# Six convolution taps moved from chunk 10 to chunks 11 and 12, and one copy of k behind the sigmoids

**Profiler page.** How to read it: one execution, slowest core, us unless ns; L and a number is a source line. 1 busy time by engine, 2 the same in 40 slices (tenths; PEclk the granted TensorE clock), 3 DMA queues, 4 the chain that set the end, 5 groups by cost and what they waited for, 6 DMA issues and landing times.

```text
span 1759.8 us, 22599 instructions
## 1 busy us (share of the span) xinstructions
PE 1719.5 (98%) x7871; PEld 1274.9 (72%) x7871; DVE 1530.6 (87%) x1274; ACT 1060.8 (60%) x814; POOL 181.3 (10%) x180
## 2 busy tenths in 40 slices
PE   7999989999999999999999999999999999999977
PEld 6888878878886777777777777777777777777646
DVE  4999988957577999999999999999999999999875
ACT  5222222245266777777777777777777777777544
POOL 1000000000001111211121112111211111111100
PEclk9999999999999999999999999999999999999979
DMA  5333322223387999999999999999999999999461
GB/s 179 96 96 96 96 84 61 77 67 97 132 326 298 362 371 367 373 368 375 364 368 373 371 363 377 371 368 363 372 375 366 359 375 368 365 371 372 181 244 48
DMA packets 110614, 485.39 MB, mean 276 GB/s; under 512 B 11443, under 2 KB 20619, under 8 KB 77232
## 3 DMA queue, kind: packets, MB, share of 16 engines
q1 hardware_dynamic: 102240, 464.88, 71.0%
q0 software_dynamic: 8208, 19.99, 3.6%
q10 hardware_dynamic: 128, 0.03, 0.0%
HBM read 476.71 MB, written 16.78 MB: 280 GB/s over the span
## 4 chain that ended last, share of the span: by engine, by line
PE 95%; DVE 2%; DMA 1%; ACT 1%; issue 0%; ACTq 0%; DVEq 0%; SPq 0%
PE banks L839 35%; PE banks L555 22%; PE banks L861 20%; PE banks L844 5%; PE banks L943 2%; PE banks L831 2%; PE banks L762 1%; PE banks L822 1%; PE banks L813 1%; DVE cv L1450 1%; PE banks L918 1%; PE banks L773 1%; PE banks L679 0%; DMA b_raw<-in_b_gu 0%; PE banks L638 0%
## 5 line engine op out<-in xcount | busy, mean ns | idle before, releaser
L1757 DVE TENSOR_TENSOR lo<-wslot,hi 128x2048 fp32r<-128x2048 f32 x253 | 567.7, 2282 | 28.1 <-ACT hi L1155 28.1
L1155 ACT CAST hi<-wslot 128x2048 fp32r<-128x2048 f32 x252 | 482.1, 1913 | 163.6 <-PE banks L839 111.7
L1762 DVE TENSOR_TENSOR lo<-wslot,hi 128x2048 fp32r<-128x2048 f32 x128 | 292.9, 2289 | 47.1 <-ACT hi L1164 47.1
L1164 ACT CAST hi<-wslot 128x2048 fp32r<-128x2048 f32 x128 | 244.8, 1915 | 110.4 <-PE banks L839 79.6
L839 PE MATMUL banks<-hi,xT_lo 128*96 128x512 f32 x896 | 243.1, 393 | 0.0
L839 PE MATMUL banks<-hi,xT_hi 128*96 128x512 f32 x896 | 243.0, 393 | 0.0
L839 PE MATMUL banks<-lo,xT_hi 128*96 128x512 f32 x896 | 242.9, 392 | 0.0
L989 ACT CAST whi<-raw 128x1024 fp32r<-128x1024 f32 x80 | 83.9, 1053 | 260.4 <-DMA raw<-in_w_in 200.0
L839 PEld LDWEIGHTS banks<-lo,xT_hi 128*96 128x96 f32 x896 | 144.6, 161 | 62.2
L839 PEld LDWEIGHTS banks<-hi,xT_lo 128*96 128x96 f32 x896 | 144.6, 161 | 62.1
L839 PEld LDWEIGHTS banks<-hi,xT_hi 128*96 128x96 f32 x896 | 144.3, 161 | 62.4 <-DVE lo L1757 0.4
(11 more groups left out here) (266 smaller groups left out, 2368.3 us busy)
## 6 DMA issues: line engine op xcount, KB each, us to landing
wslot<-in_w_gu SPq DMA_DIRECT2D x256, 1024.0 KB, 7.0
wslot<-in_w_down SPq DMA_DIRECT2D x128, 1024.0 KB, 7.8
raw<-in_w_in SPq DMA_DIRECT2D x40, 512.0 KB, 3.7
raw<-in_w_in SPq DMA_DIRECT2D x32, 256.0 KB, 3.1
yb<-y_rows SPq DMA_DIRECT2D x4, 2048.0 KB, 10.4
raw<-in_w_ret_out SPq DMA_DIRECT2D x8, 512.0 KB, 3.8
raw<-in_w_conv_out SPq DMA_DIRECT2D x8, 512.0 KB, 3.7
raw<-in_w_o SPq DMA_DIRECT2D x8, 512.0 KB, 3.8
```

The costliest lines, as they stand in the source:

```text
L1155: nc.scalar.copy(hi[s % 4][:], wslot[s][:]).then_inc(gu_hi, 1)
L1164: nc.scalar.copy(hi[r][:], wslot[GU_SLOTS + r][:]).then_inc(dn_hi, 1)
L1757: V.tensor_tensor(lo[s][:], wslot[s][:], hi[s % 4][:].bitcast(F32), ALU.subtract).then_inc(gu_lo, 1)
L1762: V.tensor_tensor(lo[GU_SLOTS + r][:], wslot[GU_SLOTS + r][:], hi[r][:].bitcast(F32), ALU.subtract).then_inc(dn_lo, 1)
```

**Old kernel.**

- time, median of 3 runs: 1760.48 us (1760.43 to 1761.97)
- the profiled execution's own time: 1761.58 us
- its span in the profile: 1759.8 us
- PE busy: 1719.5 us (98%)
- DVE busy: 1530.6 us (87%)
- ACT busy: 1060.8 us (60%)
- chain that ended last, by engine: PE 95%, DVE 2%, DMA 1%, ACT 1%

**Reference program.**

```python
h = rms_norm(x, g_mix[i])
u = h @ w_in[i]
q, k, v, g_ret, glu_a, glu_b, m_ret, m_conv = jnp.split(u, splits, axis=-1)
q = rotary(q.reshape(b, s, RET_HEADS, RET_QK_DIM), pos)
k = rotary(k.reshape(b, s, RET_HEADS, RET_QK_DIM), pos) * (RET_QK_DIM ** -0.5)
ret = retention_chunkwise(q, k, v.reshape(b, s, RET_HEADS, RET_V_DIM))   # 4 chunks of 128 tokens, a state between them
y_ret = (jax.nn.silu(g_ret) * head_group_norm(ret, ret_gn_w[i])) @ w_ret_out[i]
c = causal_depthwise_conv(glu_a * jax.nn.sigmoid(glu_b), w_dw[i], b_dw[i])   # 31 taps, 1024 channels
y_conv = jax.nn.silu(layer_norm(c, conv_ln_w[i], conv_ln_b[i])) @ w_conv_out[i] + b_conv_out[i]
x = x + (jax.nn.sigmoid(m_ret) * y_ret + jax.nn.sigmoid(m_conv) * y_conv) @ w_o[i]
```

**Modification.** Two taps are left behind (10, 2) instead of eight; (11, 1), (11, 2) and (12, 0) get two more each. ACT's copy of the second transposed k moves from (11, 2) to (11, 3), where it comes behind the sigmoids of chunk 10. `turn_qk(0)` waits for two of chunk 9's four banks instead of all four, and DVE waits for all four itself ahead of its first `turned_qk`.

```diff
-              (10, 0): 8, (10, 1): 8, (10, 2): 8, (10, 3): 2, (11, 0): 8, (11, 1): 1, (11, 2): 6, (11, 3): 8,
-              (12, 0): 1, (12, 1): 6, (12, 2): 8, (12, 3): 1, (13, 0): 8, (13, 1): 8, (13, 2): 6}
+              (10, 0): 8, (10, 1): 8, (10, 2): 2, (10, 3): 2, (11, 0): 8, (11, 1): 3, (11, 2): 8, (11, 3): 8,
+              (12, 0): 3, (12, 1): 6, (12, 2): 8, (12, 3): 1, (13, 0): 8, (13, 1): 8, (13, 2): 6}
...
-        K_TURNED = {(10, 3): 0, (11, 2): 1, (12, 1): 2, (13, 0): 3}
+        K_TURNED = {(10, 3): 0, (11, 3): 1, (12, 1): 2, (13, 0): 3}
...
             def turn_qk(j):
                 if j == 0:
...
-                    wait_evacuated(pe, CH_MC - 1, 4)
+                    wait_evacuated(pe, CH_MC - 1, 2)
...
             def turned_qk(j):
                 dve.wait_ge(qkT_done, j + 1)
+                if j == 0:
+                    wait_evacuated(dve, CH_MC - 1, 4)
```

**After the run.** Run time stayed within half a per cent, down by 0.37%.

| | before | after |
|---|---|---|
| time, median (7 runs each) | 1761.04 us (1760.43 to 1762.55) | 1755.35 us (1754.17 to 1756.22) |
| ratio of the times, 95% interval | | 0.9963 [0.9954, 0.9973], a gain of 4.8 to 8.1 us |
| the profiled execution's own time | 1761.58 us | 1754.66 us |
| its span in the profile | 1759.8 us | 1752.7 us |

The kernel became faster: by 5.7 us (0.32%) between the two medians, by 0.37% (6.5 us) by the ratio of the runs; 1753.3 us was predicted. In the changed kernel the lines from `turned_qk` on stand two lines lower (1502 is now 1504).

The account below looks back on a forecast made before the run. The prediction took PE to set the mixing stage's pace but for one place. Savings of 8.25 us less 1.1 us of new waits gave 1760.48 - 8.25 + 1.1 = 1753.3 us, range 1751.8 to 1756.3.

Parts of the forecast that it names:

- The 5.3 us stand goes: Behind the first step of chunk 10, PE's wait for DVE to empty chunk 9's banks: nearly all 5.3 us go.
- The slower PE work behind that stand, 1.65 us, comes back: Behind PE's stand at chunk 10: 0.85 us return in 24 matmuls, 0.8 us in the transposes of k and q.
- ScalarE's (ACT's) later copy of the second k removes PE's 1.3 us wait at chunk 11: Copying behind the sigmoids frees chunk 10's banks before PE starts chunk 11, removing its 1.3 us wait.
- New waits of PE for DVE's second turned q and second masked scores give back 1.1 us: In chunk 11, PE, further ahead than DVE, meets two short waits: 1.1 us together, somewhat under one tap pair's 1.3.
- From chunk 12 on both engines run as before, only earlier: From chunk 12, PE and DVE run unchanged but earlier; the experts behind are PE's, so the shift reaches the end.
- The way to a slower end: At three places given tap pairs, PE waits 1.3 us and loses 1.65 behind: 8.9 us, 1761.1 us; slower, chance 0.03.

**Why the prediction was right in direction and size, and which term was off.**

The main cause of the gain is the six convolution taps that no longer stand on VectorE (DVE) in front of the emptying of chunk 9's banks, for which TensorE (PE) waited: moved alone, with nothing else changed, they shortened PE's stretch from the end of step (10, 0) to the first product with the state from 43.26 to 37.78 us, 5.5 of the 7.0 us that the whole change gains there (36.30 us). All distances of this stretch are of one trace each.

- *The 5.3 us stand goes.* Right. PE waited 5.3 us for DVE's emptying before the change; after it the list of waits has no such line. The two banks that PE then needs were predicted to be free just as PE arrives, and so they were: DVE emptied the second at 240.61 us, and PE ended the step ahead at 240.62. With the taps alone put back into the changed kernel PE stood 3.8 us again.
- *The slower PE work behind that stand, 1.65 us, comes back.* Right. Before the change the eight transposes and 24 matmuls behind the stand took 1.94 + 6.31 us; in a kernel without a stand 1.07 + 5.47, which is 1.71 less. With the taps put back they took 1.07 + 7.09, so the shorter stand still cost 1.62.
- *ScalarE's (ACT's) later copy of the second k removes PE's 1.3 us wait at chunk 11.* The wait is gone, but its worth was not 1.3 us in this kernel: with the copy put back alone the wait returned, PE's two new waits for DVE (next point) went, and the stretch stayed at 36.29 us against 36.30. It is worth 1.44 us only when four taps are also taken off DVE's path ahead of the second scores. So the prediction added two terms, this one and the next, where the longer of two paths counts.
- *New waits of PE for DVE's second turned q and second masked scores give back 1.1 us.* They came, but this is the term that was mis-sized: they cost 1.54 us. It was taken as somewhat under one pair of taps, where two pairs lie on DVE's path by then. With the four taps of chunk 11 moved into chunk 12 both waits went and the stretch fell by 1.54 us, to 34.76. That is 8.5 us under the kernel before, where 8.25 was predicted ahead of the loss.
- *From chunk 12 on both engines run as before, only earlier.* Right: from the same point to PE's first transposes behind chunk 13 the gain is 6.98 us, and the spans of the two profiles differ by 7.1 us.
- *The way to a slower end*, each of three pairs of taps making PE wait 1.3 us and lose 1.65 us behind it, did not come: two pairs cost 1.54 us together, PE does not wait behind the third, and the granted clock stayed at 1.00 from 260 to 284 us, around both waits.

The net of 7.15 us predicted stands against 6.96 us in the trace of the stretch. That it came so near is partly luck: ahead of the new waits 0.25 us more were won than predicted, the waits cost 0.44 us more, and the two offset each other. The medians differ by 5.7 us, and the interval of the ratio, 4.8 to 8.1 us, holds both. Why the medians show about a microsecond less than the traces is not settled. Sixteen further runs of the kernel before had a median of 1761.88 us, 6.5 us above the changed kernel's, and in eight traces the time at which PE reached the end of step (10, 0) spread by 1.9 us, so medians of seven runs need not agree to a microsecond.

**What to carry to other kernels.**

Where a fast engine stands for a slower one that has unrelated work queued ahead of the awaited operation, move that work behind it, and count the clock that the stand costs as well as the stand. Then draw the slower engine's own path through the same stretch: once it sets the pace, further waits removed on the fast engine exchange one wait for another, so their worth is not the sum of the wait rows. Put the moved work where the slower engine itself waited: here moving four of the six taps on from chunk 11 into chunk 12 was worth another 1.5 us of the stretch.

**What the runs showed of the hardware.**

I had not expected how late PE's granted clock falls. The clock (the column PEclk, behind the busy times of PE, PEld, DVE, ACT and POOL) in slices of 2 us of the changed kernel with the six taps put back, where PE stood from 239.9 to 243.7 us:

```profile
240.00:242.00 2.00, 0.00 (x0) 0.00 (x0) 2.00 (x4) 0.00 (x0) 0.00 (x0) 1.00 0.37 70
242.00:244.00 2.00, 0.28 (x3) 0.31 (x4) 1.93 (x4) 0.99 (x2) 0.00 (x0) 1.00 0.51 193
244.00:246.00 2.00, 2.00 (x12) 1.71 (x10) 1.75 (x3) 2.00 (x4) 0.00 (x0) 0.67 0.00 0
246.00:248.00 2.00, 2.00 (x7) 1.51 (x6) 2.00 (x4) 0.57 (x1) 0.00 (x0) 0.50 0.01 4
```

The clock was still at its full 2.4 GHz through the whole stand and fell to the half, 1.2 GHz, when PE was already at work again: all of the 1.62 us lost lies in the matmuls behind. Before the change, with a stand of 5.3 us from 240.25 us, it fell within the stand, and the loss behind it was 1.71 us, hardly more:

```profile
242.00:244.00 2.00, 0.00 (x0) 0.00 (x0) 2.00 (x4) 0.50 (x1) 0.00 (x0) 0.57 0.67 240
```

Stands of 1.1 us (PE's first turn waiting for all four banks again) and 1.5 us (the taps moved alone) left it at 1.00 from 236 to 250 us. The Trainium skill, TensorE: Matmul & The Clock Gate, section Part 1: The HAM clock gate, says that the clock takes one of two levels, that the throttled one is the default, and that activity releases it. The traces agree on the levels, 0.50 and 1.00, with values between them only in slices in which it changed, and on the release: it was back at 1.00 in 250 to 252 us, with PE at work since 243.7. No run here shows the default.
